# Reordering the table building and the S5 work of the first supertile in a gMLP/S5 block

**Trace summary.** How to read it: one execution, slowest core, us unless ns; L and a number is a source line. 1 busy time by engine, 2 the same in 40 slices (tenths; PEclk the granted TensorE clock), 3 DMA queues, 4 the chain that set the end, 5 groups by cost and what they waited for, 6 DMA issues and landing times.

```text
span 2269.0 us, 36743 instructions; the slowest of 8 cores (2250.4 to 2269.0 us)
## 1 busy us (share of the span) xinstructions
PE 2114.6 (93%) x11152; PEld 984.6 (43%) x11152; DVE 1193.1 (53%) x1833; ACT 826.1 (36%) x1251; POOL 810.5 (36%) x1086
## 2 busy tenths in 40 slices
PE   0797759999999999999999999999999999999995
PEld 0343324444444444444444444444444444444442
DVE  6759214593265813585265923576245942558132
ACT  2252112543235422453225422454225532353223
POOL 3558001670136401571116601463016701364015
PEclk9999779999999999999999999999999999999998
DMA  6856589632836346542746338462765327352421
GB/s 170 183 133 143 108 151 261 206 130 84 222 112 216 112 127 199 184 163 75 174 159 218 118 97 218 142 212 75 134 211 204 131 84 222 108 183 73 140 93 75
DMA packets 172237, 343.12 MB, mean 151 GB/s; under 512 B 89104, under 2 KB 89104, under 8 KB 172048
## 3 DMA queue, kind: packets, MB, share of 16 engines
q1 hardware_dynamic: 157648, 288.33, 42.4%
q0 software_dynamic: 14400, 52.44, 9.5%
HBM read 290.11 MB, written 69.48 MB: 158 GB/s over the span
## 4 chain that ended last, share of the span: by engine, by line
PE 79%; DVE 10%; issue 3%; DMA 3%; POOL 3%; ACT 1%; DVEq 0%; SPq 0%; POOLq 0%; ACTq 0%
PE psA L425 61%; PE psA L436 14%; POOL s L1156 1%; DVE s L1013 1%; PE psA L537 1%; DVE s L995 1%; DVE bn L1023 1%; DMA gyd<-ub 1%; PE psA L477 1%; DMA y<-s 1%; PE psA L454 1%; PE psA L470 1%; DVE gusz L790 1%; DVE xnT L961 1%; DVE s L989 1%
## 5 line engine op out<-in xcount | busy, mean ns | idle before, releaser
L425 PE MATMUL psA<-xnT,ring 128*128 128x512 bf16 x5056 | 1169.5, 381 | 2.9 <-ACT vn L695 2.9
L425 PEld LDWEIGHTS psA<-xnT,ring 128*128 128x128 bf16 x5056 | 482.8, 98 | 561.7 <-issue 13.8
L1081 DVE SCALAR_TENSOR_TENSOR vn<-th,psA 128x512 bf16<-128x512 bf16 x128 | 88.0, 687 | 441.7 <-PE psA L425 441.2
L1320 POOL TENSOR_TENSOR szb<-tq,szb 128x512 bf16<-128x512 bf16 x64 | 73.7, 1151 | 592.2 <-DVE tq L1092 592.2
L425 PE MATMUL psA<-gusz,ring 128*128 128x512 bf16 x1024 | 240.6, 379 | 0.0
L436 PE MATMUL psA<-ring,xnT 128*128 128x512 bf16 x1024 | 227.4, 381 | 11.1 <-ACT vn L695 10.2
L436 PE MATMUL psA<-ring,vn 128*128 128x512 bf16 x1024 | 222.3, 379 | 0.0
L1102 DVE SCALAR_TENSOR_TENSOR tq<-th,psA 128x512 bf16<-128x512 bf16 x128 | 88.0, 687 | 174.8 <-PE psA L425 167.1
L1023 DVE BATCH_NORM_STATS2 bn<-psA 128x6 f32<-128x512 f32 x128 | 82.5, 686 | 174.6 <-ACT psA L700 173.5
L740 ACT ACTIVATE th<-psA 128x512 bf16<-128x512 f32 x128 | 76.5, 597 | 264.9 <-PE psA L425 264.9
L769 ACT ACTIVATE th<-psA 128x512 bf16<-128x512 f32 x128 | 76.4, 597 | 248.5 <-PE psA L425 248.5
(11 more groups left out here) (147 smaller groups left out, 2305.8 us busy)
## 6 DMA issues: line engine op xcount, KB each, us to landing
ring<-wsc SPq DMA_DIRECT2D x252, 512.0 KB, 4.6
xin<-x SPq DMA_DIRECT2D x88, 512.0 KB, 8.2
y<-s POOLq DMA_DIRECT2D x64, 512.0 KB, 4.2
ring<-wf POOLq DMA_DIRECT2D x36, 512.0 KB, 9.6
wsc<-ring SPq DMA_DIRECT2D x36, 512.0 KB, 8.5
gusz<-x SPq DMA_DIRECT2D x32, 512.0 KB, 7.7
ub<-xT SPq DMA_DIRECT2D x23, 512.0 KB, 9.4
U<-xT SPq DMA_DIRECT2D x16, 512.0 KB, 12.0
```

The costliest lines, as they stand in the source:

```text
L425: i = e.matmul(bank(bk), lhsT=ring[slot][:, step * k + o:step * k + o + 128], rhs=rhs(k), start=(k == 0), stop=(k == nk - 1))
L1081: e.scalar_tensor_tensor(out=yag[:, ct, 512 * h:512 * h + 512], in0=th[:, i % 4, :], scalar=1.0, in1=bank((6, 7, 2, 3)[i % 4]), op0=ALU.ad ...
```

**Old kernel.**

- median of 3 runs: 2282.24 us (2277.03, 2282.24, 2454.06)
- profiled execution: 2270.54 us, span 2269.0 us
- TensorE busy over the span: 2114.6 us (93%)
- VectorE, ScalarE, GpSimd busy: 1193.1, 826.1, 810.5 us

**Reference program.**

```python
def layernorm(x, g, b):
    mu = mean(x); xc = x - mu
    return xc * rsqrt(mean(xc * xc) + EPS) * g + b

def gmlp_spatial_gating(u, v, ln_g, ln_b, w_s, b_s):      # chunks of 128 positions, 8 heads
    vc = layernorm(v, ln_g, ln_b).reshape(B, S // 128, 128, 8, 128)
    mixed = einsum('hts,bcshd->bcthd', tril(w_s), vc) + b_s.T[:, :, None]
    return u * mixed.reshape(B, S, 1024)

def s5_scan(xb, lam_re, lam_im, log_dt, b, c, d_skip):    # 32 groups of 16 channels, 64 complex states
    abar = exp(lam * exp(log_dt)); bbar = (abar - 1) / lam * b
    h_t = abar * h_{t-1} + bbar @ u_t                     # along the sequence
    return real(c @ h_t) + d_skip * xb

def reference(x, ...):                                    # x (32, 2048, 1024) float32
    xn = rmsnorm(x, norm_gain)
    u_a, v_a, z_a, x_b, z_b, g_a, g_b = split(xn @ w_in)  # 1024,1024,1024,512,512,1024,1024 columns
    y_a = gmlp_spatial_gating(gelu(u_a), gelu(v_a), ...)
    y_a = (y_a * silu(z_a)) @ w_a_down
    p, q = split(gelu(s5_scan(x_b, ...)) @ w_glu)
    y_b = (p * sigmoid(q) * silu(z_b)) @ w_b_down
    merged = sigmoid(g_a) * y_a + sigmoid(g_b) * y_b
    return rmsnorm(x + merged @ w_out, final_gain)
```

**Change tried.** All of it is in the first supertile, apart from the layout in which the float32 weights are handed over.

- VectorE adds the last three squares of the root mean square directly after the powers. The scaled B matrices, the first input table and the identity follow behind the sum, and the other input tables behind `xnT`. GpSimd builds the fourth input table and the masked B matrices (`BM`), after all of `EC` and `ES`.
- The output tables are built during the V stage: two on VectorE after V rows 3 to 6, two on GpSimd after rows 0 to 3. The transposes of the input tables move from the U stage into V rows 4 to 7.
- The kernel matmuls stand after U tile 0, all four together, and the kernel rows are made, written out and read back behind the V stage, before the state scans.
- Seven of the eight S5 input steps come in the U stage. The four S5 outputs take the places of the other supertiles. Spatial mixing lags by 4 tiles and no longer by 6.
- `VF` of table 2 lies in `xin[2]`, and `RR` in `junk`. The `x` rows of the second supertile are loaded, and squared, later.
- A weight block lies in HBM as 4 x 128 x 512 and no longer as 128 x 2048.

```diff
-    wf_d = dt("wf", [NBLK, 128, 2048])
+    wf_d = dt("wf", [NBLK, 4, 128, 512])
-    RR = s5[:, 2, :].bitcast(BF16)[:, 0:960].rearrange("p (T w) -> p T w", T=4)
+    RR = junk[:, 0:960].rearrange("p (T w) -> p T w", T=4)
-    VF = [a.rearrange("p (q r n c) -> p q r n c", q=4, r=2, n=8) for a in (xin[0][:], xin[1][:], rs_bc[:], xin[3][:])]
+    VF = [a.rearrange("p (q r n c) -> p q r n c", q=4, r=2, n=8) for a in (xin[0][:], xin[1][:], xin[2][:], xin[3][:])]
...
 
-                for i in range(16, 20):
-                    next_w(i)
                 e.wait_ge(d_tab, marks["R"])
                 e.dma_start(out=krd.rearrange("T p w -> p T w"), in_=RR).then_inc(q_krw, 16)
                 e.wait_ge(q_krw, 16)
                 for i in range(8):
                     e.dma_start(out=Kc[16 * i:16 * i + 16, :, :],
                                 in_=krd.rearrange("T (g h) w -> h (T g) w", g=8)[:, :, 112 - 16 * i:240 - 16 * i]).then_inc(q_krr, 16)
-                next_w(20)
-                next_w(21)
-                gy_write(st, 0)
-                gy_write(st, 1)
-                gy_read(st, 0)
-            else:
-                gy_write(st, 0)
-                next_w(16)
-                next_w(17)
-                gy_read(st, 0)
-                gy_write(st, 1)
-                next_w(18)
-                gy_read(st, 1)
-                next_w(19)
-                gy_write(st, 2)
...
-            if st == 0:
                 e.wait_ge(p_rk, 4)
                 e.dma_start(out=fg_bc[:], in_=final_gain.unsqueeze(0).to_broadcast([128, D])).then_inc(q_fg, 16)
-                gy_write(st, 2)
-                gy_read(st, 1)
-                gy_write(st, 3)
-                gy_read(st, 2)
-                gy_read(st, 3)
-            else:
-                gy_read(st, 2)
-                gy_write(st, 3)
-                next_w(20)
-                gy_read(st, 3)
-                next_w(21)
...
+            if st == 0 and nxt:
+                e.wait_ge(a_vv, 8)
+                for C in range(4):
+                    load_x(1, C)
+            gy_write(st, 0)
+            next_w(16)
+            next_w(17)
+            gy_read(st, 0)
+            gy_write(st, 1)
+            next_w(18)
+            gy_read(st, 1)
+            next_w(19)
+            gy_write(st, 2)
+            if st == 0 and nxt:
+                for C in range(4, 8):
+                    e.wait_ge(a_sq, C - 3)
+                    load_x(1, C)
+            elif st > 0:
+                for C in range(4):
+
+                    if nxt:
+                        e.wait_ge(a_sq, 8 * st + 5 + C)
+                    load_row(st, C)
+            gy_read(st, 2)
+            gy_write(st, 3)
+            next_w(20)
+            gy_read(st, 3)
+            next_w(21)
+            if st == 0:
+                for C in range(4):
+                    e.wait_ge(a_vv, 8)
+                    if nxt:
+                        e.wait_ge(a_sq, 5 + C)
+                    load_row(0, C)
...
         def first_kernels(T):
 
             if T == 0:
-                e.wait_ge(a_zb, 8)
+                e.wait_ge(a_tr, 8)
+                e.wait_ge(o_bm, 5)
             if T < 2:
                 e.wait_ge(d_tab, marks["V", T])
             else:
                 e.wait_ge(o_vt, 2 * (T - 1))
-            for s in range(4):
-                for ri in range(2):
-                    i = e.matmul(bank(4)[32 * s:32 * s + 32, 128 * T:128 * T + 128], lhsT=BM[:, 4 * T + s, ri, :],
+            for ri in range(2):
+                for s in range(4):
+                    i = e.matmul(bank(7)[32 * s:32 * s + 32, 128 * T:128 * T + 128], lhsT=BM[:, 4 * T + s, ri, :],
                                  rhs=VF[T][:, s, ri, :, :].rearrange("p n c -> p (n c)"),
                                  start=(ri == 0), stop=(ri == 1), tile_position=(0, 32 * s), skip_group_check=True)
             i.then_inc(p_rk, 1)
...
                 if st == 0:
                     if C == 0:
                         first_spatial()
+                    elif C >= 4:
+                        first_states(2 * C - 8)
+                        first_states(2 * C - 7)
                 elif C in (1, 3):
                     s5_in(st, C // 2)
             for i in range(16):
@@ -517,15 +520,18 @@
                 else:
                     e.wait_ge(a_u, 16 * st + i - 5)
                 tile(gp("U", ct // 2), 128 * (ct % 2), 256, 8, xh(h), (4, 5, 2, 3, 0, 1)[i % 6], p_u)
-                if st == 0 and i < 8:
-                    first_states(i)
-                elif st == 0 and i % 2 == 1:
-                    s5_in(st, (i - 9) // 2)
+                if st == 0 and i == 0:
+                    for T in range(4):
+                        first_kernels(T)
+                elif st == 0 and i % 2 == 0:
+                    s5_in(st, i // 2 - 1)
...
-                if st == 0 and i < 3:
-                    if i == 0:
-                        first_kernels(0)
-                    first_kernels(i + 1)
-                if i in S5OUT[st == 0]:
-                    s5_out(st, S5OUT[st == 0].index(i))
+                if i in (1, 4, 7, 10):
+                    s5_out(st, i // 3)
...
+                if st == 0 and C >= 4:
+                    first_states(2 * C - 8)
+                    first_states(2 * C - 7)
...
-                    first_states(i - 1)
-                if nxt and i % 4 == 3:
+                if st == 0 and i < 4:
+                    first_outputs(i)
+                if nxt and st > 0 and i % 4 == 3:
                     square(st + 1, i // 4)
...
-                if st == 0 and i < 3:
-                    if i == 0:
-                        first_outputs(0)
-                    first_outputs(i + 1)
-                if i in S5OUT[st == 0]:
-                    T = S5OUT[st == 0].index(i)
+                if st == 0 and nxt and i in (3, 4, 5, 6, 11, 12, 13, 14):
+                    square(1, (3, 4, 5, 6, 11, 12, 13, 14).index(i))
+                if i in (1, 4, 7, 10):
+                    T = i // 3
...
-
-        e.wait_ge(q_w, 64)
+        for k in (5, 6, 7):
+            add_squares(k)
         g3 = lambda a: a.rearrange("p (q c) -> p q c", c=16)
         bq = lambda a: a.unsqueeze(2).to_broadcast([128, 16, 16])
         X1, X2 = big[:, 0:512], big[:, 512:1024]
         BB = [g3(big[:, 1024:1280]), g3(big[:, 1280:1536])]
-        for k_, (a_, b_, op_) in enumerate((("BR", "BI", ALU.subtract), ("BI", "BR", ALU.add))):
-            tt(g3(X1[:, 0:256]), g3(P_(a_)), bq(KR), ALU.mult)
-            tt(g3(X2[:, 0:256]), g3(P_(b_)), bq(KI), ALU.mult)
-            tt(BB[k_], g3(X1[:, 0:256]), g3(X2[:, 0:256]), op_)
-            add_squares(5 + k_)
-        t(e.tensor_copy(out=IDB, in_=P_("ID")))
-        add_squares(7)
-        tt(WM, WM, P_("MK").unsqueeze(1).to_broadcast([128, 8, 128]), ALU.mult)
-        marks["wsp"] = n_tab[0]
...
-        input_table(0)
         e.wait_ge(p_sum, 1)
         ts(ss8[:], bank(0)[:, 0:8], EPS, None, ALU.add, ALU.bypass)
         marks["ms"] = n_tab[0]
-        input_table(1)
+
+        e.wait_ge(q_w, 64)
+        for k_, (a_, b_, op_) in enumerate((("BR", "BI", ALU.subtract), ("BI", "BR", ALU.add))):
+            tt(g3(X1[:, 0:256]), g3(P_(a_)), bq(KR), ALU.mult)
+            tt(g3(X2[:, 0:256]), g3(P_(b_)), bq(KI), ALU.mult)
+            tt(BB[k_], g3(X1[:, 0:256]), g3(X2[:, 0:256]), op_)
+        marks["BB"] = n_tab[0]
+        t(e.tensor_copy(out=IDB, in_=P_("ID")))
+        input_table(0)
         for k in range(8):
             xn(0, k)
+        tt(WM, WM, P_("MK").unsqueeze(1).to_broadcast([128, 8, 128]), ALU.mult)
+        marks["wsp"] = n_tab[0]
+        ts(TB[:], TB[:], 2.0, None, ALU.mult, ALU.bypass)
...
-                        input_table(C + 1)
-                    elif C == 4:
-                        t(e.tensor_copy(out=WsT[:], in_=WM))
-                        marks["WsT"] = n_tab[0]
-                    elif C == 5:
-                        mask_inputs()
+                        input_table(C)
+                    elif C < 7:
+                        output_table((C - 3) // 2, (C - 3) % 2)
                 elif C in (2, 5):
                     rotate_in(st, C // 3)
                 elif C in (3, 6):
                     scans(st, C // 3 - 1)
-            for u in range(0 if st == 0 else 2, 4 if st == 0 else 8):
+            if st == 0:
+                kernel_rows()
+            for u in range(0 if st == 0 else 2, 7 if st == 0 else 8):
...
-                if st == 0 and i in (0, 2, 4, 6):
-                    rotate_in(st, 4 + i // 2)
-                    scans(st, 4 + i // 2)
+                if st == 0 and i == 0:
+                    rotate_in(st, 7)
+                    scans(st, 7)
                 if i >= LAG[st == 0]:
                     mix(i - LAG[st == 0])
             for i in range(16 - LAG[st == 0], 16):
                 mix(i)
-            if st == 0:
-                for T in range(2):
-                    output_table(T, 0)
```

(147 more changed lines are left out.)

23 lines of the change are left out of this document (11 added, 12 removed).

**After the run.** The kernel now needs 0.61% less time.

| | before | after |
|---|---|---|
| median of 8 runs each | 2280.0 us | 2265.17 us |
| ratio after to before, with its 95% interval | | 0.9939 [0.9915, 0.9964] |
| profiled execution: span of the slowest core | 2269.0 us (core 7) | 2267.5 us (core 1) |
| median of the eight cores' spans in it | 2260.5 us | 2253.2 us |

The kernel became 0.6% faster, some 14 us, a third of what was forecast. In all ratios here, executions in which one die ran at a lower clock than the other are left out; in the last two experiments every execution was of that kind, so only the cores of the other die, 0 to 3, are compared there.

The account below looks back on a forecast made before the run. TensorE was taken to bound the kernel nearly everywhere except in the first supertile. GLU beginning near 279 instead of 305.15 us, plus 16 us less of its waits, made 42 us, giving 2240 us, range 2222 to 2264.

Parts of the forecast that it names:

- The waits for the kernels and the output tables, 11.1 and 8.6 us, go whole: First supertile: with the kernels made behind V, TensorE's waits of 11.1 and 8.6 us should vanish entirely.
- Of the 24.4 us for the S5 output ahead of GLU, 16 go: Before GLU: the last S5 output gets about 17 us to travel, removing 16 of 24.4 us; full queues keep the rest.
- GLU begins at 279 and no longer at 305 us: First supertile: GLU's start should move from 305.15 to near 279 us, before counting its own waits shrinking by 16 us.
- Scaled inputs come 4 us earlier: Start of the kernel: freeing the sum from an input table and B's scaling should bring xnT forward about 4 us.
- The V stage eats those 4 us and 5 more, in a wait behind U tile 0: V stage: about 14 us more VectorE work makes TensorE wait after U tile 0, costing the start's 4 us and 5 more.
- The chain of rotations and mixing on VectorE, and not TensorE, sets where AD begins: Before AD: rotations should begin near 140 us, not 143.28, and mixing end near 216, not 218.84, hardly showing V's delay.
- Little of it is given back later: After GLU in the first supertile: of the 42 us gained in all, little should be lost again.
- Steady supertiles don't change: Supertiles after the first: their time should stay the same.
- The way to a slower kernel, casts with shorter rows: Weight casts: quarter-length rows issue and land later, TensorE waits, possibly 2300 us; chance of over 2% slower 0.04.

Follow-up runs that it names:

- the last two experiments: Changed kernel with scaling, write-back and store edits, against the kernel before: slowest core 0.987; kernel before with only the store in 128 pieces: 0.997.

**Why the prediction was wrong.**

The forecast was 2240 us with a range of 2222 to 2264; the median was 2265.17, and the kernel was 0.6% faster where I had expected 1.8%.

**The main cause of the outcome.** The new order does win its time: from the start of AD to the start of BD, TensorE needs 46 us less (121.4 us before, 75.5 after, from the medians over the cores). Two losses take most of that away, so that the second supertile's V stage begins only 11 us earlier.

The larger loss, 22 us, comes in WO, where TensorE waits 12.0 to 21.9 us for float32 weights. The casts of those weights wait for ring slots whose old blocks have not been written back, and the write-backs are slow and late because of a 4 KB store of row factors in 1024 pieces of 4 bytes. While it is under way, the DMA engines of the slowest core move about 30 GB/s for 15 us (75 to 117 GB/s over all cores from 300 to 325 us), and the sync queue waits for it before it issues the next write-back. The store was changed alone, to 128 pieces of 32 bytes; its factors then reach the rows in another order, so the second supertile is scaled differently, with the same amount of work. From 300 to 325 us the cores moved 224 to 274 GB/s, the wait for weights fell from 17.2 to 4.0 us (medians), and the second supertile's V stage began 13.1 us earlier. The shorter rows of the float32 weights are a second cause of this wait: with the old rows of 2048 put back alone it fell to 7.1 us, and that V stage began 7.1 us earlier.

The smaller loss, 12.8 us, comes ahead of AD: the inputs are scaled behind the first input table, which takes longer than before. With the inputs scaled ahead of it, AD began 9.0 us earlier.

With three edits at once (that store, the write-backs issued ahead of it, and the inputs scaled before the first table) the second supertile's V stage began 37 us ahead of the kernel before (medians over cores 0 to 3).

Point by point:

- *The waits for the kernels and the output tables, 11.1 and 8.6 us, go whole.* Right: none is left.
- *Of the 24.4 us for the S5 output ahead of GLU, 16 go.* Right in kind, too small: 2.1 us were left on the profiled core, 0 to 7.3 over all. From the start of GLU to the start of BD the median fell from 39.1 to 19.3 us.
- *GLU begins at 279 and no longer at 305 us.* It came later than that: 288.73 us on the profiled core. The terms named for these 26 us, 11.1 and 8.6 of waits and nearly 3 at the end of the mixing, give 22.5; the rest had no source. From AD to GLU the median did fall by 26 us, from 82.3 to 56.2, so what is missing was lost ahead of AD. The waits that went took low clocks with them: the granted clock was 0.74 from 220 to 240 us and 0.66 from 260 to 280 before, and is 1.00 in the whole of this stretch after.
- *Scaled inputs come 4 us earlier.* Wrong in sign. The sum over the squares did come earlier (46.29 us and no longer 48.72), but the first scaled input moved from 61.93 to 70.44 us. The first input table stands ahead of it, and the sum of the prediction has nothing for that. Before, this table took 4.7 us of VectorE (from 49.81 us), with GpSimd idle beside it; now it takes 11.9 us (from 58.26 us), beside GpSimd's work on its rotation tables. Two 128x512 products of VectorE took 5.18 us and no longer 1.49. The Trainium skill, "GPSIMD Engine Reference", section Specifications, says that GpSimd shares its SBUF interfaces with VectorE, with contention where a VectorE instruction has two SBUF inputs; the trace agrees, 5.18 us beside GpSimd's products against 1.49 us alone. No run took GpSimd's work away from beside the table, so the share of the contention is read from the trace alone. With the inputs scaled ahead of the table they started at 59.27 us, 2.7 us earlier than in the kernel before.
- *The V stage eats those 4 us and 5 more, in a wait behind U tile 0.* Right in size, wrong in place: V took 51.3 us and no longer 42.0, but the wait behind U tile 0 was 1.7 us. In V, TensorE waited 4.3 us on core 1 for ScalarE's copies of the transposed input tables; these transposes now stand there. U was 19.5 us late, 10.2 of them already when V began.
- *The chain of rotations and mixing on VectorE, and not TensorE, sets where AD begins, so the delay in V hardly shows; the mixing ends near 216 us.* This step failed. The rotations begin behind a TensorE product of U, so they moved with it, to 150.23 us and not 140. The last mixing product began at 226.70 us, and AD 5 us after it had ended, with no wait of TensorE in the last 30 us. The chain took up only part of the delay: TensorE's waits between U and AD fell from 11.3 to 7.9 us on core 1, the transposes left this stretch, and AD came 12.8 us later than before, where the forecast had it hardly later.
- *Little of it is given back later.* This step failed too, and it cost the most: 22 us. The prediction read the full DMA queues only as a reason why some of the S5 wait would stay, and did not follow the casts of the WO blocks back to their write-backs. In the old order, TensorE came to WO at 381 us; by then the store lay 60 us or more back, and on the profiled core the DMA engines moved 314 GB/s again from 340 to 350 us. It now comes at 348 us. No run put the loads of the second supertile's `x` rows, which the change moved to shortly before this store, back to their old place; their share in the load of the DMA engines stays open.
- *Steady supertiles don't change.* Nearly, on most cores: from V of the second supertile to the end the median core takes 1839.6 us against 1838.5. But three of the eight cores take 1846.3 to 1856.5 us, where all eight took 1837 to 1840 before. The slowest of them has 7.5 us of waits for the S5 output and 5.4 for normalized rows in later supertiles. The slowest core sets the time, so this took the rest of the gain in that execution. Why single cores lose time there stays open; no run isolates it.
- *The way to a slower kernel, casts with shorter rows.* It did not make the kernel slower, but it is part of what went wrong: an issue took 0.74 us of GpSimd and no longer 0.54, and with the old rows put back the wait for weights fell from 17.2 to 7.1 us. GpSimd's tables play no part in that wait; the casts waited for write-backs.

**What to carry to other kernels.**

When a stage is brought forward, follow its transfers back to what lets them start: here the weights of a late stage needed a slot, the slot a write-back, and the write-back a queue that was waiting for a tiny store. And look at what the other engine does beside a table that is moved: the same VectorE product cost 0.75 us alone and up to 2.6 us beside GpSimd. Losses of 12.8 and 22 us hid a gain of 46, so a small net result is no sign that the main idea was small.

**What the runs showed of the hardware.**

- A 4 KB store in 1024 pieces of 4 bytes, beside weight and row transfers, came with 15 us in which the DMA engines of the slowest core showed a share of 0.66 to 1.19 and moved 26 to 32 GB/s, and with 75 to 117 GB/s over the eight cores from 300 to 325 us. In 128 pieces of 32 bytes, the same 4 KB came with 224 to 274 GB/s in that stretch. The time is not spent on the small pieces: while it is under way, packets of 4 bytes take 10 ns each in the mean on core 1, but packets of 4096 bytes take 2138 ns each in those 15 us, and 240 ns on the same core with the store in 128 pieces. The Trainium skill, "DMA: Bandwidth & Descriptors", section Specifications, says that below 512 bytes the DMA engines read, modify and write; that fits the direction, but both sizes lie below it, so no run here shows that this is the mechanism.
- The time from this store to the load behind it depends on what else is under way: 12.5 to 16.5 us before, 20.2 to 36.3 us after the change. In 128 pieces it is 9.0 to 14.7 us in the changed kernel, 16.4 to 23.8 us on cores 0 to 3 with the two other edits beside it, and 4.1 to 12.7 us on these cores in the kernel before.
- Casts of 512 KB in rows of 512 elements landed in 12.9 us in the median and took GpSimd 0.74 us each to issue; in rows of 2048 elements, in the kernel before, 9.6 and 0.54 us.
